# Splitting the last gate/up weight piece of each expert into a gate pass and an up pass

### What does this kernel compute?

```python
def expert_block(args):
    xb, e = args
    h = xb @ w_gu[e] + b_gu[e]                 # 1024 -> 2 x 1024: gate columns, then up columns
    gt = jnp.minimum(h[:, :D_FF], 7.0)
    up = jnp.clip(h[:, D_FF:], -7.0, 7.0)
    return ((up + 1.0) * (gt * jax.nn.sigmoid(1.702 * gt))) @ w_dn[e] + b_dn[e]
```

### What was edited?

On TensorE, the product of gate/up pieces 0 to 2 stays as it is. The biases come next, then `gather_sample`, then piece 3: all of its gate columns first (counting up the new `g_done`), then all of its up columns (counting up `piece_free`). The gather's first tile stays ahead of the transposes, its second tile goes behind them, and `combine(i, 1)` goes into the middle of the down product, after k step 3. On VectorE, `activate` clamps the gate after `g_done`, multiplies it by the sigmoid, and only then waits for the up columns, with two operations left after them. ScalarE's and SyncE's programs are not touched. The core of the diff (renamed counters are left out):

```diff
@@ gather
-            def gather(pair, half, bank=1):
-
-                for t in range(2):
+            def gather(pair, half, bank=1, tiles=(0, 1)):
+
+                for t in tiles:
...
-                last.then_inc(gathered, 1)
+                if tiles[-1] == 1:
+                    last.then_inc(gathered, 1)
@@ expert on TensorE
-                for k in range(KD):
+
+                def product_gu(slot, k, n):
+
+                    for half in range(2):
+                        c0 = n * DF + half * 512
+                        last = pe.matmul(psum[2 + n][half * CAP:(half + 1) * CAP, :], xe[q // 2][k // 4][:, k % 4, of * CAP:(of + 1) * CAP],
+                                         weights_gu(slot, k % 2, c0), start=(k == 0), stop=(k == KD - 1), skip_group_check=True)
+                    return last
+
+                for k in range(KD - 2):
...
                     for n in range(2):
-                        for half in range(2):
...
+                        last = product_gu(slot, k, n)
                     if k % 2:
                         last.then_inc(piece_free, 1)
                 pe.wait_ge(sel_ready, i + 1)
                 pe.wait_ge(ye_copied, i + 1)
-                if more_rows:
-                    pe.wait_ge(xe_copied, i + 2)
-                    gather_sample(pair + 1, of)
                 for half in range(2):
                     pe.matmul(psum[5][half * CAP:(half + 1) * CAP, :], own_row[96:128, :],
                               bias[96:128, half * 512:(half + 1) * 512], start=True, stop=False, skip_group_check=True)
                 for n in range(2):
                     rows = slice(32 + 32 * n, 64 + 32 * n)
                     for half in range(2):
-                        last = pe.matmul(psum[2 + n][half * CAP:(half + 1) * CAP, :], own_row[rows, :],
-                                         bias[rows, half * 512:(half + 1) * 512], start=False, stop=True, skip_group_check=True)
-                last.then_inc(gu_done, 1)
+                        pe.matmul(psum[2 + n][half * CAP:(half + 1) * CAP, :], own_row[rows, :],
+                                  bias[rows, half * 512:(half + 1) * 512], start=False, stop=False, skip_group_check=True)
+                if more_rows:
+                    pe.wait_ge(xe_copied, i + 2)
+                    gather_sample(pair + 1, of)
+                slot = piece(3)
+                for n, done in enumerate((g_done, piece_free)):
+                    for k in (KD - 2, KD - 1):
+                        last = product_gu(slot, k, n)
+                    last.then_inc(done, 1)
                 pe.wait_ge(pgT_copied, i + 1)
...
                     combine(i, 0)
                     if more_rows:
-                        gather(pair + 1, of)
+                        gather(pair + 1, of, tiles=(0,))
                 pe.wait_ge(act_ready, i + 2)
                 pe.wait_ge(act_copied, i + 1)
                 for c in range(4):
...
                 last.then_inc(act_turned, 1)
                 if final:
                     bring_rows(1)
-                else:
-                    combine(i, 1)
+                elif more_rows:
+                    gather(pair + 1, of, tiles=(1,))
                 pe.wait_ge(act_copied, i + 2)
                 for k in range(KD):
...
                     if k % 4 == 3:
                         last.then_inc(piece_free, 1)
+                    if k == 3 and not final:
+                        combine(i, 1)
@@ activate on VectorE
-                dve.wait_ge(gu_done, i + 1)
+                dve.wait_ge(g_done, i + 1)
                 dve.wait_ge(sg_ready, i + 1)
-                dve.wait_ge(ug_ready, i + 1)
+                dve.wait_ge(gs_ready, i + 1)
                 dve.tensor_scalar(g_lim, psum[2][:, :], 7.0, None, ALU.min).then_inc(g_ready, 1)
+                dve.wait_ge(g_ready, i + 1)
+                dve.wait_ge(sg_ready, i + 2)
+                dve.tensor_tensor(sg, g_lim, sg, ALU.mult).then_inc(gs_ready, 1)
+                dve.wait_ge(piece_free, i * PIECES + (PIECES + 4))
                 dve.wait_ge(act_ready, i + 1)
                 dve.tensor_scalar(u_lim, psum[3][:, :], 7.0, -7.0, ALU.min, ALU.max).then_inc(u_ready, 1)
                 dve.wait_ge(u_ready, i + 2)
-                dve.wait_ge(g_ready, i + 1)
-                dve.scalar_tensor_tensor(out=u_lim, in0=u_lim, scalar=1.0, in1=g_lim, op0=ALU.add, op1=ALU.mult).then_inc(ug_ready, 1)
-                dve.wait_ge(ug_ready, i + 2)
-                dve.wait_ge(sg_ready, i + 2)
+                dve.wait_ge(gs_ready, i + 2)
                 dve.wait_ge(act_turned, i + 1)
-                dve.tensor_tensor(act_rows, u_lim, sg, ALU.mult).then_inc(act_ready, 1)
+                dve.scalar_tensor_tensor(out=act_rows, in0=u_lim, scalar=1.0, in1=sg, op0=ALU.add, op1=ALU.mult).then_inc(act_ready, 1)
```

More of the change, by code:

```diff
@@ L422, in trunk_kernel @@
         gathered, pg_turned, xe_copied, pgT_copied = sem("gathered"), sem("pg_turned"), sem("xe_copied"), sem("pgT_copied")
-        gu_done, g_ready, u_ready, sg_ready = sem("gu_done"), sem("g_ready"), sem("u_ready"), sem("sg_ready")
-        ug_ready, act_ready = sem("ug_ready"), sem("act_ready")
+        g_done, g_ready, u_ready, sg_ready = sem("g_done"), sem("g_ready"), sem("u_ready"), sem("sg_ready")
+        gs_ready, act_ready = sem("gs_ready"), sem("act_ready")
         act_turned, act_copied, ye_copied = sem("act_turned"), sem("act_copied"), sem("ye_copied")
@@ L452, in trunk_kernel @@
                    "act": [(s_, 1) for s_ in (sg_ready, act_copied)],
-                   "dve": [(s_, 1) for s_ in (u_ready, ug_ready, act_ready)] + [(y_added, 5)]}
+                   "dve": [(s_, 1) for s_ in (u_ready, gs_ready, act_ready)] + [(y_added, 5)]}
         def start_counts(eng, name):
@@ L1394, in expert @@
                     for n in range(2):
-                        for half in range(2):
-                            c0 = n * DF + half * 512
-                            last = pe.matmul(psum[2 + n][half * CAP:(half + 1) * CAP, :], xe[q // 2][k // 4][:, k % 4, of * CAP:(of + 1) * CAP],
-                                             weights_gu(slot, k % 2, c0), start=(k == 0), stop=False, skip_group_check=True)
+                        last = product_gu(slot, k, n)
                     if k % 2:
```

### Where does the old version spend its time?

How to read it: one execution, slowest core, us unless ns; L and a number is a source line. 1 busy time by engine, 2 the same in 40 slices (tenths; PEclk the granted TensorE clock), 3 DMA queues, 4 the chain that set the end, 5 groups by cost and what they waited for, 6 DMA issues and landing times.

```text
span 1402.2 us, 21186 instructions
## 1 busy us (share of the span) xinstructions
PE 1361.8 (97%) x8324; PEld 699.9 (50%) x8324; DVE 434.3 (31%) x940; ACT 247.7 (18%) x448; POOL 92.6 (7%) x122
## 2 busy tenths in 40 slices
PE   9999999999999999999999999999999999999996
PEld 6666999867775433343334333343333433343332
DVE  0345764863336411121112211121111211122114
ACT  1125531352313110110100110010110111010101
POOL 0031400204000000000000000000000000000000
PEclk9999999999999999999999999999999999999998
DMA  8831340738796889999999999999999999999993
GB/s 295 284 110 53 113 166 10 211 120 270 213 359 266 352 368 422 428 427 428 428 428 428 429 430 428 428 430 428 428 428 429 428 429 429 429 428 429 427 427 150
DMA packets 79328, 477.07 MB, mean 340 GB/s; under 512 B 9686, under 2 KB 38054, under 8 KB 54374
## 3 DMA queue, kind: packets, MB, share of 16 engines
q1 hardware_dynamic: 75028, 465.12, 82.1%
q0 software_dynamic: 2288, 9.51, 1.8%
q10 hardware_dynamic: 1954, 1.63, 0.4%
HBM read 471.81 MB, written 8.59 MB: 343 GB/s over the span
## 4 chain that ended last, share of the span: by engine, by line
PE 87%; DVE 8%; issue 3%; DMA 1%; ACT 1%; DVEq 0%; SPq 0%
PE bank L1397 32%; PE bank L1441 16%; PE bank L1051 5%; DVE work L2598 3%; PE bank L813 3%; PE bank L1332 2%; PE bank L797 2%; PE bank L1220 2%; PE bank L1311 2%; PE bank L868 2%; PE bank L870 2%; PE bank L876 2%; PE bank L1238 2%; DVE gates L2579 2%; DVE gates L2576 2%
## 5 line engine op out<-in xcount | busy, mean ns | idle before, releaser
L1441 PE MATMUL bank<-big,gates 128*64 128x512 f32 x768 | 171.4, 595 | 0.0
L2574 DVE TENSOR_SCALAR gates<-bank 128x512 f32<-128x512 f32 x32 | 22.1, 691 | 450.0 <-PE bank L1412 450.0
L1397 PE MATMUL bank<-big,gates 128*64 128x512 f32 x640 | 143.0, 593 | 0.0
L1397 PE MATMUL bank<-big,work 128*64 128x512 f32 x512 | 113.4, 595 | 0.0
L1441 PEld LDWEIGHTS bank<-big,gates 128*64 128x64 f32 x768 | 53.0, 137 | 114.1 <-issue 114.1
L1749 ACT ACTIVATE gates<-gates 128x512 f32<-128x512 f32 x32 | 20.1, 629 | 489.0 <-DVE gates L2574 489.0
L1837 POOL TENSOR_TENSOR work<-small,nsaT 128x192 f32<-128x192 f32 x64 | 30.7, 512 | 952.3 <-PE bank L1344 836.4
L2598 DVE TENSOR_TENSOR work<-work,bank 128x512 f32<-128x512 f32 x124 | 79.4, 682 | 38.2 <-PE bank L1332 38.2
L1397 PEld LDWEIGHTS bank<-big,gates 128*64 128x64 f32 x640 | 45.3, 137 | 88.1 <-issue 88.0
L1332 PE MATMUL bank<-gates 64*128 64x512 f32 x248 | 70.0, 641 | 17.0 <-DVE work L2598 17.0
L1397 PE MATMUL bank<-big,front_cols 128*64 128x512 f32 x384 | 85.1, 592 | 0.0
(11 more groups left out here) (432 smaller groups left out, 1723.4 us busy)
## 6 DMA issues: line engine op xcount, KB each, us to landing
big<-in_w_gu SPq DMA_DIRECT2D x96, 2048.0 KB, 19.7
big<-in_w_dn SPq DMA_DIRECT2D x48, 2048.0 KB, 23.2
front_rows<-in_w_gu SPq DMA_DIRECT2D x16, 2048.0 KB, 20.4
front_cols<-in_w_gu SPq DMA_DIRECT2D x15, 2048.0 KB, 18.4
front_cols<-in_w_dn SPq DMA_DIRECT2D x8, 2048.0 KB, 23.1
front_rows<-in_w_dn SPq DMA_DIRECT2D x8, 2048.0 KB, 25.1
big<-in_w_in SPq DMA_DIRECT2D x5, 2048.0 KB, 7.8
big<-in_cache_cmp_kv SPq DMA_DIRECT2D x64, 128.0 KB, 2.6
```

Of the source, the lines that this page charges most:

```text
L1397: last = pe.matmul(psum[2 + n][half * CAP:(half + 1) * CAP, :], xe[q // 2][k // 4][:, k % 4, of * CAP:(of + 1) * CAP], weights_gu(slot, k ...
L1441: last = pe.matmul(psum[5][half * CAP:(half + 1) * CAP, :], act_T[:, k % 4, (k // 4) * CAP:(k // 4 + 1) * CAP], ring_dn[slot][:, k % 4, ha ...
```

### How long did it take before?

| | us |
|---|---|
| median of three runs | 1404.01 |
| the profiled execution | 1403.99 |
| its span, first to last instruction | 1402.2 |
| TensorE busy in the span | 1361.8 |
| VectorE busy | 434.3 |
| ScalarE busy | 247.7 |
| granted TensorE clock, mean | 0.997 |

### Did it help?

The edit cost 0.68% of the run time.

The changed kernel takes 1413.97 us, the median of four runs (1413.81 to 1414.04), against 1404.03 for the kernel before in the same comparison. The ratio is 1.0068, with a 95% interval of 1.0056 to 1.0080: slower by about 10 us. The forecast was 1419, with a range from 1411 to 1436. The span of the profiled execution goes from 1402.2 to 1412.4 us.

A forecast was written before the change was run, and what follows sets the result against it. TensorE (97% busy) was taken as the bound, with weight DMA almost level. Terms summed to a 29.28 us period against 28.79, 0.49 more for thirty experts: 14.7 us on 1404.0, so 1419 us, range 1411 to 1436.

The forecast's parts named there:

- A: Likeliest case, chance 0.60: time as summed, 1413 to 1426 us, with TensorE idle before down because of ScalarE's program order.
- Item 1: Six k steps of gate/up on TensorE, with tile-shape changes in and out: 10.45 us.
- Item 2: Biases, then sample part of the gather on TensorE: 1.10 us with sample matmuls running beside the biases; bounds 1.04 and 1.53.
- Rival B: Sample part not hidden beside the biases: that step costs 1.53 us, period 29.71, time 1432 us; chance 0.20.
- Item 3: Piece 3 on TensorE, gate then up: 3.44 us plus 0.14 for a shape change, 3.58 us.
- Item 4: First combine 1.06 us and first gather tile 0.95 before the transposes; VectorE's chain covered by 0.2 us.
- Item 5: TensorE's 0.55 us wait for VectorE before the second combine disappears, since that combine stands four k steps later.
- Item 6: New wait for ScalarE's copies before down: 2.88 us from first transpose to down (3.06 with longer spacing), 1.3 idle.
- Item 7: The rest on TensorE: down 7.02, shape change 0.14, combine 1.06, third combine and turned gates 1.04; 9.26 us.
- Rival C: Faster: ScalarE's activation copy done early, period about 28.0, weights at 29.4 us an expert become the bound; 1399 us; chance 0.08.

The follow-up runs named there:

- E5: Changed kernel with the sample part of the gather ahead of the biases again, piece 3 still after both: 1428.30 us.
- E1: Changed kernel with ScalarE's copy of the transposed activations moved ahead of its copy of the gathered rows: 1399.79 us, ratio 0.9968 to the kernel before.
- E3: Changed kernel with the second combine back ahead of the down product, behind the second gather tile: 1399.93 us, ratio 0.9967 to the kernel before.
- E7: E1 with down pieces inside the loop loading only two of four k rows, 1 MB instead of 2 MB: 1375.65 us, median of two runs.
- E8: E1 with the second layer norm's parameter loads issued four pieces later, behind the last expert's piece 3: 1399.62 us, ratio 0.9963 to the kernel before.

### Why was the prediction right, and where its size was off?

The case that came is A: the wait that ScalarE's order makes, with the sample part hidden. The time, 1413.97, lies at A's lower end (1413 to 1426; its lowest period, 29.12, gives 1413.9). Item by item, from the timeline of the kernel after:

- Item 1, six k steps: 10.45 predicted, 10.45 measured (611.22 to 621.67).
- Item 2, biases and sample: 1.10 predicted, 1.06 measured. The row was right against the rule. A matmul leaves two records here (six bias matmuls, twelve records). The first records of the biases start in program order, from 621.67 on; but the sample records (L1311) start at 621.71, and the biases' second records, whose matmuls stand ahead of them in the program, at 622.15. Of the records, then, the sentence of the Trainium skill (TensorE: Matmul & The Clock Gate, Step-by-step: what each phase is for) that matmuls stay in program order does not hold. Rival B falls with E5 as its counterpart: where the sample part isn't hidden the time is 1428.
- Item 3, piece 3: 3.58 predicted, 3.58 measured (622.73 to 626.31).
- Item 4, first combine and first gather tile: 1.06 and 0.95 predicted, 1.06 and 1.00 measured. The transposes didn't wait for VectorE, save once for 0.7 us.
- Item 5: the wait at the second combine is gone, as predicted.
- **Item 6 is the term that was mis-sized:** 2.88 predicted, 2.71 measured. ScalarE's two copies stand 0.49 apart, as taken, and the rest follows as written. But the prediction let the second gather tile begin when the transposes had ended, 0.75 after their start. It begins 0.48 after it (628.37 to 628.85), while the last of them are still running: the end of a row is not when the next matmul may start. The tile itself takes 1.06 to its end instead of 0.95, so the way up to ScalarE's first copy is 1.57 instead of 1.74. The wait that the item gives, 1.3 us beside 1.6 of work, does not follow from its own terms: 0.75 and 0.95 are 1.70 of work, which leaves 1.18. Measured are 1.18 of wait and 1.53 of work.
- Item 7: 9.26 predicted, 9.27 measured (601.95 to 611.22).

The sum is 29.13 instead of 29.28, and thirty times the difference of 0.34 from 28.79 are 10.2 us, against 14.7. Medians give 9.9. A miss of 0.15 us in a period of 29 was a third of the effect, because the effect itself is the small difference of two large sums.

One sentence was wrong in substance. The prediction said that the lead over the weights would stop shrinking, though its own period of 29.28 is under the 29.4 that the weights need. The landings show it shrinking at half the pace. Nothing came of it, since the lead was not used up: TensorE waits for no weights in the kernel after.

Rival C was wrong as to the kernel after, but its price was right for a kernel in which ScalarE isn't in the way: it said 1399, with TensorE held by weights; E1 and E3 give 1399.8 and 1399.9. E7 shows that it is the weights. The 16.3 us that C put from the landing of the last piece 3 to the end of down are what E1 shows (1365.57 to 1381.83). The landing itself, 3.4 us earlier than before by C (1363.2), came at 1365.6 in the profiled execution of E1 and at 1363.1 in that of E8.

The answer to where the gain went: the change takes 0.55 us of wait and 0.47 us of bias time out of each expert, adds 0.28 us of shape changes, and then waits 1.18 us for a copy in ScalarE's program, which it did not touch. E1 and E3, which remove or fill that wait, beat both kernels, by 0.3% against before; most of what their shorter periods would bring is lost to the weights, as E7 shows. And most of that 0.3% needs no split of piece 3: E6, the new order of the biases alone in the kernel before, is 0.2% ahead of before with a period of 28.28 us. E2, the whole change but with the gather in one piece, is no faster (1401.89 us, period 28.73). The period of the whole change gets under E6's only with ScalarE's order mended (27.88 in E1) or its wait filled (27.92 in E3); the split of piece 3 by itself was not run.

### What carries over to other kernels?

When a step that counts up a semaphore is moved, look up every engine that waits for that semaphore and read what stands behind the wait in its program: here the counter moved behind the transposes on TensorE, and the copy that TensorE itself needed next was queued behind it on ScalarE. A wait can also be filled instead of removed (E3), which costs the other engine nothing. Before pricing a saving per step, hold the period against the transfer that runs beside it: here periods of 27.88 (E1) and 28.28 (E6) end within 3 us of each other, because both kernels go on at 29.36 once the lead over the weights is used up.

### What did the runs show of the hardware that was not expected?

Matmuls on one 32-row group ran almost free beside those on the other three: 1.06 us for biases and sample part together, where the biases alone take 1.04 in the last expert, so the sixteen sample records cost 0.02 us. In the opposite order the same records cost 0.49 (1.53). Which of the two is issued first decided 14 us of the launch between E5 and the kernel after.

One 2 MB piece can land some 1.4 us late without a cause that the runs show. In the profiled execution of E1 the last piece 3 landed 6.3 us after the piece before it; in the kernel before, the kernel after, E2, E3, E5, E6 and E8 the same two landings are 4.8 to 5.0 us apart. The layer norm's parameters, issued from 1350.2 us on, 21 us after that piece, looked like the cause, but E3 issues them at the same time and its piece isn't late.
